# Modulation strips of the heads stage: from TensorE to VectorE

### What is the reference?

```python
for i in range(DEPTH_2):
    ...
    shift, scale, gate = jnp.split(jax.nn.silu(c) @ ada_w + ada_b, 3, axis=-1)
    shift_c, scale_c, gate_c = jnp.split(jax.nn.silu(c_ctx) @ ada_w + ada_b, 3, axis=-1)
    h = modulate(x, g_norm, shift[:, None], scale[:, None])
    hc = modulate(ctx, g_norm, shift_c, scale_c)
```

### What was edited?

The heads' strip list loses its modulation strips. Fourteen of the 16 strips are computed by VectorE in the heads stage, in halves of 4 x 128 rows, each half with a buffer and a semaphore of its own; two more move to the merge stage, which now has ten. TensorE sums all 24 in one form: four matmuls on the sums that VectorE left in `ada_acc`. The tables say after which tile (`(it, tt)`) a half is computed or a strip summed, and with which split strip a half is loaded. Some small tiles get other addresses.

```diff
-HEAD_STRIPS = ("q", "v", "ff", "ada", "ada", "fb", "i", "ada", "ada", "ga")
+HEAD_STRIPS = ("q", "v", "ff", "fb", "i", "ga")
 GATE_STRIPS = ("u|gb", "u|gb")
 MERGE_STRIPS = ("ma", "mb", "pa", "pb")
 
 GATE_SLOT = (0, 1, None, 2, 3, None, 4, 5, None, 6, 7, None, 8, 9, 10, 11)
 
-HEAD_ADA, HEAD_SUM = {(1, 1): 3, (2, 0): 4, (5, 0): 7, (6, 0): 8}, {(2, 0): 3, (2, 1): 4, (5, 1): 7, (6, 1): 8}
-
-
-MERGE_ADA = {(0, 6): (0, 0), (0, 7): (0, 1), (1, 1): (1, 0), (1, 2): (1, 1), (1, 3): (2, 0), (1, 4): (2, 1), (1, 5): (3, 0),
-             (1, 6): (3, 1), (2, 1): (4, 0), (2, 2): (4, 1), (2, 3): (5, 0), (2, 4): (5, 1), (2, 5): (6, 0), (2, 6): (6, 1),
-             (3, 1): (7, 0), (3, 2): (7, 1)}
-MERGE_SUM = {(1, 1): 0, (1, 4): 1, (1, 6): 2, (2, 0): 3, (2, 4): 4, (2, 6): 5, (3, 0): 6, (3, 4): 7}
-MERGE_LOAD = {(1, 0): 0, (1, 1): 1, (1, 2): 2, (2, 0): 3, (2, 1): 4, (2, 2): 5, (3, 0): 6, (3, 1): 7}
-N_ADA = 8
+
+
+N_HEAD_ADA, N_ADA = 14, 24
+HEAD_ADA = {(0, 2): (0,), (0, 3): (1,), (0, 4): (2,), (0, 5): (3,), (0, 6): (4,), (0, 7): (5,), (0, 8): (6,), (0, 9): (7,),
+            (0, 10): (8, 9), (1, 7): (10, 11, 12, 13), (1, 9): (14,), (1, 10): (15,), (2, 7): (16, 17, 18, 19), (2, 9): (20,),
+            (2, 10): (21,), (3, 7): (22, 23, 24, 25), (3, 9): (26,), (3, 10): (27,)}
+HEAD_SUM = {(0, 5): 0, (0, 7): 1, (0, 9): 2, (0, 10): 3, (1, 0): 4, (1, 9): 5, (1, 10): 6, (1, 11): 7, (2, 9): 8, (2, 10): 9,
+            (2, 11): 10, (3, 9): 11, (3, 10): 12, (3, 11): 13}
+HEAD_LOAD = {2: (0, 1), 4: (2, 3), 5: (4, 5), 6: (6, 7), 7: (8, 9), 8: (10, 11), 12: (12,), 13: (13, 14, 15, 16),
+             14: (17,), 18: (18,), 19: (19, 20, 21, 22), 20: (23,), 24: (24,), 25: (25, 26, 27)}
+MERGE_ADA = {(0, 6): 28, (0, 7): 29, (1, 1): 30, (1, 2): 31, (1, 3): 32, (1, 4): 33, (1, 5): 34, (1, 6): 35, (2, 1): 36,
+             (2, 2): 37, (2, 3): 38, (2, 4): 39, (2, 5): 40, (2, 6): 41, (3, 0): 42, (3, 1): 43, (3, 2): 44, (3, 3): 45,
+             (3, 4): 46, (3, 5): 47}
+MERGE_SUM = {(1, 1): 14, (1, 4): 15, (1, 6): 16, (2, 0): 17, (2, 4): 18, (2, 6): 19, (3, 0): 20, (3, 3): 21, (3, 5): 22,
+             (3, 7): 23}
+MERGE_LOAD = {(1, 0): 14, (1, 1): 15, (1, 2): 16, (2, 0): 17, (2, 1): 18, (2, 2): 19, (3, 0): 20, (3, 1): 21, (3, 2): 22,
+              (3, 3): 23}
...
-        cT = at("cT", [P, 2 * KT + 32], F32, region(192))
-        ada_sb = [at(f"ada_sb{n}", [P, STRIP], F32, b) for n, b in enumerate((r_s + 10 * KB,))]
-        ada_w = at("ada_w", [P, 2, 2048], F32, r_y)
-        ada_acc = at("ada_acc", [P, 2, STRIP], F32, r_s + 16 * KB)
-
-        def ada_mid(ph, it, s):
-
-            return ada_sb[0]
-
-        pick2 = at("pick2", [P, 2], F32, region(32))
+        cT = at("cT", [P, 2 * KT], F32, region(64))
+        ada_half_w = [at(f"ada_half{n}", [P, KT // 2, STRIP], F32, b) for n, b in enumerate((r_s + 4 * KB, r_yb + 8 * KB))]
+        ada_strip_w = at("ada_strip", [P, 2, 2048], F32, r_y)
+        ada_acc = [at(f"ada_acc{n}", [P, 2, STRIP], F32, r_s + b * KB) for n, b in enumerate((10, 16))]
+
...
-                    kinds = (tuple(ph.strips[s - 2:s]) if s >= 2 else
-                             tuple(ph.strips[-2:] if not (isinstance(it, int) and it == 0) else ph.last)[s:] + tuple(ph.strips[:s]))
-                    splits = sum(k != "ada" for k in kinds)
-                    if kinds[0] == "ada":
-                        sp.wait_ge(s_ada, ph.a(it, s) - (2 - splits) + 1)
-                    else:
-                        sp.wait_ge(s_lo, ph.k(it, s) - splits + 1)
+                    sp.wait_ge(s_lo, ph.k(it, s) - 1)
                 for dst, part in src:
                     sp.dma_start(dst, part).then_inc(s_raw[s % 2], 16 * (2 // len(src)))
 
+            def ada_cols(n):
+                return (ada0 if n < 12 else ada1)[:, :, n % 12 * STRIP:(n % 12 + 1) * STRIP]
+
+            def ada_loads(k):
+                for i in HEAD_LOAD.get(k, ()):
+                    h = i % 2
+                    if i >= 2:
+                        sp.wait_ge(s_ada, 8 * (i - 1))
+                    sp.dma_start(ada_half_w[h][:, :, :], ada_cols(i // 2)[:, h * KT // 2:(h + 1) * KT // 2, :]).then_inc(s_aw[h], 16)
+
             def heads_it(it, s0=0):
                 for s, kind in list(enumerate(HEAD_STRIPS))[s0:]:
-                    if kind == "ada":
-                        n = heads.a(it, s)
-                        src = (ada0 if n < 12 else ada1)[:, :, n % 12 * STRIP:(n % 12 + 1) * STRIP]
-                    else:
-                        src = w_in[:, :, it * STRIP + IN[kind]:(it + 1) * STRIP + IN[kind]]
+                    src = w_in[:, :, it * STRIP + IN[kind]:(it + 1) * STRIP + IN[kind]]
                     load(heads, it, s, [(k_of(raw, s % 2), src)])
+                    ada_loads(heads.k(it, s))
 
...
+                    ada_loads(gates.k(it, s))
...
-                        if n == 0:
+                        if n == N_HEAD_ADA:
                             sp.wait_ge(s_yal, KT)
-                        if n >= 2:
-                            sp.wait_ge(s_ada, merge.a0 + 16 * (n - 1))
-                        sp.dma_start(k_of(ada_w, n % 2), ada1[:, :, (4 + n) * STRIP:(5 + n) * STRIP]).then_inc(s_aw[n % 2], 16)
+                        if n >= N_HEAD_ADA + 2:
+                            sp.wait_ge(s_ada, 16 * (n - 1))
+                        sp.dma_start(k_of(ada_strip_w, n % 2), ada_cols(n)).then_inc(s_aw[n % 2], 16)
...
-            def ada_part(ph, it, s, bank):
-                act.wait_ge(s_ada, ph.a(it, s) + 1)
-                nc.scalar.activation(ada_mid(ph, it, s)[:, :], ps[:, bank, 0:STRIP], ACT.Copy).then_inc(s_adasb, 1)
-
-            def ada_out(ph, it, s, bank):
-                act.wait_ge(s_adasum, ph.a(it, s) + 1)
-                nc.scalar.activation(ada[:, bass.ds(4 * ph.a(it, s), 4)], ps[:, bank, STRIP:STRIP + 4],
-                                     ACT.Copy).then_inc(s_adaev, 1)
+            def ada_out(n):
+                act.wait_ge(s_adasum, n + 1)
+                nc.scalar.activation(ada[:, 4 * n:4 * n + 4], ps[:, 7, STRIP:STRIP + 4], ACT.Copy).then_inc(s_adaev, 1)
 
...
-                        if (s, j) in HEAD_SUM:
-                            ada_out(heads, it, HEAD_SUM[s, j], 6 + heads.j(HEAD_SUM[s, j]) % 2)
-                        if (s, j) in HEAD_ADA:
-                            if first and s == 1:
-                                act.wait_ge(s_wsum, 1)
-                                nc.scalar.activation(ws_sum[:, :, :].rearrange("p g s -> p (g s)"), ps[:, 4:6, :].rearrange("p a s -> p (a s)"),
-                                                     ACT.Copy).then_inc(s_wsum, 1)
-                            ada_part(heads, it, HEAD_ADA[s, j], 6 + heads.j(HEAD_ADA[s, j]) % 2)
+                        if (it, tt) in HEAD_SUM:
+                            ada_out(HEAD_SUM[it, tt])
...
+            def ada_half(i):
+
+                n, half = i // 2, i % 2
+                if n < N_HEAD_ADA:
+                    dve.wait_ge(s_aw[half], 16 * (n + 2))
+                    w, acc = ada_half_w[half], ada_acc[0]
+                else:
+                    dve.wait_ge(s_aw[n % 2], 16 * (N_HEAD_ADA + (n - N_HEAD_ADA) // 2 + 2))
+                    w, acc = k_of(ada_strip_w, n % 2)[:, half * KT // 2:(half + 1) * KT // 2, :], ada_acc[1]
+                if i == 0:
+                    dve.wait_ge(s_setup, 2)
+                for x in range(KT // 2):
+                    k = half * KT // 2 + x
+                    if k == KT - 1 and n:
+                        dve.wait_ge(s_adasum, n)
+                    for o in range(2):
+                        part, c = ps[:, 6, o * STRIP:(o + 1) * STRIP], cT[:, 2 * k + o:2 * k + o + 1]
+                        if n or k:
+                            dve.wait_ge(s_ada, 16 * n + 2 * k + o - 1)
+                        if k == 0:
+                            v.tensor_scalar(part, w[:, x, :], c, None, ALU.mult).then_inc(s_ada, 1)
+                        else:
+                            v.scalar_tensor_tensor(part if k < KT - 1 else acc[:, o, :], w[:, x, :], c, part,
+                                                   ALU.mult, ALU.add).then_inc(s_ada, 1)
...
+                        for i in HEAD_ADA.get((it, tt), ()) if (kind, j) != ("fb", 1) else ():
+                            ada_half(i)
...
+                        for i in HEAD_ADA.get((it, 2 * x + 1), ()):
+                            ada_half(i)
...
-            def ada_strip(ph, it, s, bank):
-                a = ph.a(it, s)
-                pe.wait_ge(s_raw[s % 2], 16 * ph.n(it, s) + 32 - 16 * (s % 2))
-                free = a - 1 if ph is heads else a
-                if free > 0:
-                    pe.wait_ge(s_adaev, free)
-                w = k_of(raw, s % 2)
-                for k in range(KT):
-                    q = k % 4 * 32
-                    last = mm(ps[q:q + 32, bank, 0:STRIP], cT[:, 2 * k:2 * k + 32], w[:, k, :], start=(k < 4), stop=(k >= 4))
-                last.then_inc(s_ada, 1)
-
```

(89 more changed lines are left out.)

### Where does the old version spend its time?

The page is one execution under the profiler, slowest core; times in us unless marked ns, Lnnn a source line. Parts: engine busy times, 40 slices in busy tenths (PEclk is TensorE's granted clock), DMA queues, the critical chain, the costliest instruction groups (busy, mean ns, idle before and its releaser), DMA issues.

```text
span 1578.5 us, 21777 instructions
## 1 busy us (share of the span) xinstructions
PE 1512.4 (96%) x8776; PEld 1233.6 (78%) x8776; DVE 760.2 (48%) x1430; ACT 651.2 (41%) x1061; POOL 534.7 (34%) x472
## 2 busy tenths in 40 slices
PE   6999999999898999999999999999998989999997
PEld 5788988888777888888778987766786866666676
DVE  2338268274388225542465314777325445444423
ACT  6334243332432342223540315777415325555652
POOL 3344233323134384436342232433431330111231
PEclk9999999999999999999999999999998999999999
DMA  5533324234112145443212110210111220000111
GB/s 188 174 107 107 107 80 134 81 105 136 28 54 80 54 167 180 140 154 107 94 54 80 54 62 1 75 25 18 39 48 50 67 54 11 10 21 28 31 51 54
DMA packets 129315, 122.72 MB, mean 78 GB/s; under 512 B 11348, under 2 KB 125152, under 8 KB 129216
## 3 DMA queue, kind: packets, MB, share of 16 engines
q1 hardware_dynamic: 128960, 121.26, 24.4%
q10 hardware_dynamic: 256, 0.07, 0.0%
HBM read 116.87 MB, written 2.10 MB: 75 GB/s over the span
## 4 chain that ended last, share of the span: by engine, by line
PE 82%; DVE 11%; ACT 3%; issue 1%; POOL 1%; DMA 0%; ACTq 0%; DVEq 0%
PE ps L2059 10%; PE ps L2061 9%; PE ps L2060 9%; PE ps L2526 4%; PE ps L2547 3%; PE ps L2374 3%; PE ps L2536 3%; PE ps L2272 3%; PE ps L2271 2%; PE ps L2273 2%; PE ps L2365 2%; PE ps L2106 2%; PE ps L2134 2%; PE ps L2527 2%; PE ps L2051 2%; PE ps L2052 2%
## 5 line engine op out<-in xcount | busy, mean ns | idle before, releaser
L1157 POOL TENSOR_TENSOR w_lo<-raw,w_hi 128x512 fp32r<-128x512 f32 x320 | 419.8, 1343 | 757.6 <-ACT w_hi L668 699.3
L2059 PE MATMUL ps<-h_hi,w_hi 128*128 128x512 f32 x632 | 252.9, 400 | 4.1 <-POOL w_lo L1157 2.5
L2060 PE MATMUL ps<-h_lo,w_hi 128*128 128x512 f32 x632 | 246.9, 391 | 0.0
L2061 PE MATMUL ps<-h_hi,w_lo 128*128 128x512 f32 x632 | 246.9, 391 | 0.0
L668 ACT ACTIVATE w_hi<-raw 128x2048 fp32r<-128x2048 f32 (+1 forms) x77 | 145.5, 1889 | 131.6 <-PE ps L2061 49.0
L2059 PEld LDWEIGHTS ps<-h_hi,w_hi 128*128 128x128 f32 x632 | 119.5, 189 | 33.0 <-issue 6.3
L2061 PEld LDWEIGHTS ps<-h_hi,w_lo 128*128 128x128 f32 x632 | 119.1, 188 | 25.5
L2060 PEld LDWEIGHTS ps<-h_lo,w_hi 128*128 128x128 f32 x632 | 119.6, 189 | 23.2
L1948 DVE CUSTOM_DVE_ANT_0 prob_b<-ps,no_mask 128x768 f32<-128x768 f32 x64 | 61.0, 954 | 72.7 <-PE ps L2527 72.7
L1099 ACT ACTIVATE pT_b<-ps 128x512 f32<-128x512 f32 x96 | 52.1, 594 | 71.3 <-PE ps L2536 71.2
L2051 PE MATMUL ps<-w_hi,h_hi 128*128 128x256 f32 x256 | 73.7, 288 | 0.0
(11 more groups left out here) (450 smaller groups left out, 3391.9 us busy)
## 6 DMA issues: line engine op xcount, KB each, us to landing
raw<-in_w_in_dram SPq DMA_DIRECT2D x32, 1024.0 KB
raw<-in_ada_w_dram SPq DMA_DIRECT2D x16, 1024.0 KB
raw<-in_a_w_in_dram SPq DMA_DIRECT2D x10, 1024.0 KB
raw<-in_w_in_dram SPq DMA_DIRECT2D x16, 512.0 KB
ada_w<-in_ada_w_dram SPq DMA_DIRECT2D x8, 1024.0 KB, 6.1
raw<-in_b_w_in_dram SPq DMA_DIRECT2D x5, 1024.0 KB
raw<-in_w_proj_a_dram SPq DMA_DIRECT2D x4, 1024.0 KB
raw<-in_w_proj_b_dram SPq DMA_DIRECT2D x4, 1024.0 KB
```

The costliest lines, as they stand in the source:

```text
L1157: last = nc.gpsimd.tensor_tensor(w_lo[:, ph.w(s), p], raw[:, s % 2, p], w_hi[:, ph.w(s), p].bitcast(F32), ALU.subtract)
L2059: mm(ps[:, j, :], wh[:, k, c], xh[:, k, :], start=(k == 0), stop=False)
L2060: mm(ps[:, j, :], wh[:, k, c], xl[:, k, :], start=False, stop=False)
L2061: last = mm(ps[:, j, :], wl[:, k, c], xh[:, k, :], start=False, stop=(k == KT - 1))
```

### How fast was the old version?

| | |
|---|---|
| median of 3 executions | 1588.09 us (1581.19 to 1589.34) |
| the profiled execution's own time | 1580.69 us |
| its span | 1578.5 us |
| TensorE (PE) busy | 1512.4 us, 96% of the span |
| TensorE busy from 300 to 360 us | 59.48 us |
| VectorE (DVE) busy | 760.2 us, 48% |
| ScalarE (ACT) busy | 651.2 us, 41% |
| GpSimd (POOL) busy | 534.7 us, 34% |
| chain of waits that ended last | PE 82%, DVE 11%, ACT 3% |
| mean DMA rate | 78 GB/s |

### Faster or slower?

Change in run time: +0.94%.

The changed kernel is slower. Its median is 1599.86 us (1592.93 to 1605.0, 11 runs) against 1581.71 us (1580.78 to 1589.34, 11 runs) of the kernel before; the ratio is 1.0094, 95% interval 1.0075 to 1.0112. The profiled execution's span grew from 1578.5 to 1594.7 us, by 16.2 us. The 11 executions of the kernel before lie in two groups, 1580.8 to 1581.7 us (6) and 1587.0 to 1589.3 us (5), and its only trace is one of the lower group (1580.69 us).

What follows compares the result with a forecast made beforehand. TensorE was taken to bound the kernel: -17.1 - 8.1 + 15.2 = -10.0 us, with some 2 us of slips counted as likely. From 1588.09 us the forecast was 1580 us, range 1570 to 1593 us.

Steps and rivals of the forecast that it cites:

- the 17.1 us that were to pay for the change: TensorE, heads: the 16 modulation strips removed from its queue, about 1.07 us a strip, 17.1 us in all.
- The two strips moved into the merge stage fit under its tiles: Merge stage: VectorE's work for the two strips moved there was claimed to fit under the tiles; no separate size given.
- The sums cost TensorE 15.2 us for 16 strips: TensorE: added sums in the merge stage's form, priced from 7.6 us for 8 strips, so 15.2 us for 16.
- What leaves TensorE's queue leaves the time, -10.0 us: TensorE, busy 59.48 of 60 us from 300 to 360 us: removed work shortens the time, unless it waits for VectorE; -10.0 us.
- the terms of the sum for the heads: TensorE: strips removed -17.1 us, their partition sums removed -8.1 us, new sums for 16 strips +15.2 us.
- VectorE's added 91 us fit into its gaps: VectorE, heads: 28 halves of 3.3 us, 91 us, fit where it waited; four take 13 of 19.14 us ahead of v_tok.
- The strongest way to the other side: Heads: a late fourth half delays v_tok by 8 us in three iterations, 24 us against 10 us, giving about 1602 us.

### Why was the prediction wrong?

The forecast was 1580 us, a gain of 8 us; measured was a ratio of 1.0094, a loss of about 15 us. The main cause is ScalarE's order at the end of the merge stage, which the forecast had not looked at; the second is where the sums stand in the heads; and of the 17.1 us that were to pay for the change, at least 6.4 us had never been on the limiting engine. The forecast also set out from 1588.09 us, the median of three executions; over 11 the kernel before has a median of 1581.71 us, so 1580 us in itself was not the gain of 8 us that it seemed.

- **The two strips moved into the merge stage fit under its tiles.** This step failed. It was true of VectorE, but with ten strips there the last sum stands after the last tile, and ScalarE must copy it out. ScalarE stood 11.66 us before that 0.17 us copy, with 5.1 us of due work behind it, and the stretch from the transposes of x_again to those of c_tok took 22.8 instead of 14.4 us. With only that copy issued later, the stretch took 14.5 us and the kernel 1589.56 us, ratio 1.0016 instead of 1.0094. This is the main cause of the slowdown: 8.4 of the 16.2 us by which the profiled span grew. (The span of that run was only 4.2 us shorter, as the gates stage and the part behind c_tok took 4.6 us more; why is open.) The Trainium skill ("Perfetto Trace Analysis", section "Tensor Engine Instruction (MATMUL, LD_WEIGHTS)") calls ScalarE and VectorE "strict FIFO"; the trace agrees, as ready copies waited 11.66 us behind one that was not.

- **The sums cost TensorE 15.2 us for 16 strips.** The size was right: 23.1 us for 24 strips in the trace, 0.96 us each. Their place was not priced, and that step failed: the forecast compared each half with a gap of VectorE, and not with the sum on TensorE that waits for it. The three sums after tile 11 of the later iterations waited 0.4, 2.0 and 2.0 us for a half that VectorE does after tile 10. With the first two moved one tile on, the three waits together were 0.4 us, one stretch at the low clock fewer stood ahead of the gates stage, that stage began 5.8 us earlier, and the ratio was 1.0045.

- **What leaves TensorE's queue leaves the time, -10.0 us.** This step failed, and it carried the forecast. TensorE was busy 59.48 of 60 us, but in the first tiles of each later iteration VectorE's attention chain was almost as long, and the strips filled the slack. Without them TensorE waits: for tot_a 5.5 us instead of 0.7, for vs 2.2 us instead of none (both are tiles that VectorE writes and TensorE reads next). The chain is at its longest where GpSimd splits a strip: there two multiplications on the way to tot_a took 3.48 us before the change and 3.49 us after it, where they take 1.29 us elsewhere (last section). With 6.4 us of idle matmuls put back where the strips of tiles 3 and 4 had been, the kernel took 1595.76 us, not more than without them (1597.12 and 1599.86 us). Of the 17.1 us that left TensorE, at least 6.4 were thus worth nothing. Even with the copy and the two sums both put later, the gates stage begins only 1.5 us earlier than before, where the terms of the sum for the heads (-17.1 - 8.1 + 14 x 0.95) gave 11.9 us. The 10.4 us between the two are found in the trace of that run: from 100 us to the gates stage TensorE's waits are 13.5 us against 5.6 in the kernel before, 7.9 us more; three stretches at a low clock cost about 1.7 us each, 5.1 us; and in the first 100 us TensorE stood idle 2.1 us less (busy 86.15 against 84.04 us). That is 10.9 us, near the 10.4. These are readings of two traces; no run separated them.

- **VectorE's added 91 us fit into its gaps.** This held. The four halves ended 1.75 us ahead of v_tok, where 6 us to spare had been expected. The strongest way to the other side, a late fourth half, did not happen, although its load did come 3.22 us late: waits for v_tok rose only from 1.6 to 2.6 us. With 12 of each strip's 16 operations cut to 8 columns, which took 43 of the 92 us away, the time stayed the same (ratio 0.9973 against 0.997, both with the copy and the two sums put later).

With both repairs (the last copy issued later, two sums one tile on) the changed kernel takes 1580.87 us, ratio 0.997 (0.9953 to 0.9986), and the repairs gave back 15 us of span (1594.7 against 1579.7 us). What the idea itself is worth stays open: by the ratio about 5 us, but the kernel before took 1579.98 to 1588.58 us in that comparison, and against its one trace (span 1578.5 us) nothing is gained.

### What carries over to other kernels?

A small result has three places: where it is computed, where it is summed, and where it is copied out. Each is an entry in some engine's list, and the last, a copy of 0.17 us on an engine at 41%, cost 8.4 us because work stood behind it. When a change moves items to the end of a stage, look at what every engine that touches them has to do next.

A busy share of 59.48 of 60 us does not tell that an engine is the limit. If another engine's chain of the same tiles is as long, work taken away comes back as waits. Look at how late the partner is where the work stands: here it ended within 0.3 us of TensorE (three waits for tot_a of 0.2 us each), and the 6.4 us of work removed there were worth nothing.

### What did the runs show of the hardware?

The clock fell in stretches where it had not fallen before. These are windows of the kernel after (length, busy PE, PEld, DVE, ACT, POOL, then the granted clock, DMA share, GB/s):

```profile
250.00:254.00 4.00, 4.00 (x15) 3.45 (x15) 3.19 (x8) 1.20 (x3) 0.00 (x0) 0.59 0.71 245
308.00:312.00 4.00, 4.00 (x15) 3.39 (x14) 2.73 (x3) 1.84 (x2) 2.24 (x2) 0.59 0.37 120
359.00:363.00 4.00, 4.00 (x17) 3.63 (x17) 2.96 (x6) 0.48 (x1) 0.00 (x0) 0.57 0.79 266
```

The kernel before was granted 1.00 in all three. A mean of 0.59 is most of the 4 us at 1.2 GHz and the rest at 2.4 GHz, and 4 x (1 - 0.59) = 1.6 us of full-speed work is missing. Each followed a wait of TensorE of 1.8 to 2.0 us; ahead of the first it was this one:

```profile
248.68 2.75 PE L2085 MATMUL ps<-q_two,k_two 128*128 128x128 f32 x16 [1.84 <-DVE tot_a L1372]
```

But such a wait does not settle it. With both edits in, TensorE waits for tot_a just as long (5.5 us in three, the longest 1.8), and the clock stays at full behind each; behind the one at 247.6 us the window is this:

```profile
250.00:254.00 4.00, 4.00 (x19) 3.27 (x19) 4.00 (x9) 2.96 (x3) 0.00 (x0) 1.00 0.45 159
```

In that kernel the clock fell once in each iteration instead, at 190, 296 and 402 us, at the same place each time. The windows of that run:

```profile
190.00:196.00 6.00, 6.00 (x24) 4.88 (x24) 1.96 (x6) 3.21 (x5) 0.00 (x0) 0.72 0.59 173
296.00:302.00 6.00, 6.00 (x23) 4.88 (x23) 2.01 (x6) 3.21 (x5) 0.00 (x0) 0.72 0.54 175
402.00:408.00 6.00, 6.00 (x23) 4.87 (x23) 2.06 (x6) 3.21 (x5) 0.00 (x0) 0.72 0.63 175
```

That is 6 x (1 - 0.72) = 1.7 us each. TensorE had not waited there; what stood ahead were one-column matmuls, of the sum and of the attention's statistics, 24 records in a row:

```profile
293.91 0.94 PE L2061 MATMUL ps<-ones,ada_acc 128*128 128x1 f32 x8
294.72 1.93 PE L2120 MATMUL ps<-ones,q_two 128*128 128x1 f32 x16
```

In the kernel before, the statistics stood alone (1.8 us), and the clock stayed at 1.00 from 100 to 412 us. But the new sum beside them does not settle it either. The changed kernel has the same 24 records in iteration 2, and matmuls at full speed (0.40 us) behind them, with a granted clock of 1.00 from 296 to 302 us:

```profile
296.29 0.95 PE L2059 MATMUL ps<-ones,ada_acc 128*128 128x1 f32 x8
297.09 1.93 PE L2118 MATMUL ps<-ones,q_two 128*128 128x1 f32 x16
298.88 0.49 PE L2045 MATMUL ps<-h_hi,w_hi 128*128 128x512 f32 x1
299.20 0.40 PE L2046 MATMUL ps<-h_lo,w_hi 128*128 128x512 f32 x1
```

So the same rows were followed by a fall in one kernel and by none in the other; what decides it, no run here shows. The Trainium skill ("TensorE: Matmul & The Clock Gate", section "What's actually happening") says that the throttled state is the default and activity releases it; the trace agrees as far as the clock stood at 1.00 through the nearly unbroken work of the kernel before (309.15 of 312 us busy), and it adds that rows counted as busy can be followed by a fall.

VectorE slowed down beside GpSimd. In the kernel after, two multiplications of 128x512 on VectorE (L1367) took 1.29 us ahead of GpSimd's split of a strip and 3.49 us under it, and a single one 1.78 us:

```profile
235.67 1.29 DVE L1367 TENSOR_TENSOR q_two<-q_two,tot_a 128x512 f32<-128x512 f32 x2
242.02 6.46 POOL L1136 TENSOR_TENSOR w_lo<-raw,w_hi 128x512 fp32r<-128x512 f32 x4 [14.05 <-ACT w_hi L660]
242.16 1.78 DVE L1367 TENSOR_TENSOR kb<-kb,tot_b 128x512 f32<-128x512 f32 x1
243.87 3.49 DVE L1367 TENSOR_TENSOR q_two<-q_two,tot_b 128x512 f32<-128x512 f32 x2
247.28 1.35 DVE L1372 TENSOR_TENSOR tot_a<-tot_b 128x32 f32<-128x32 f32 x2
```

The wait of 1.84 us for tot_a at 248.68 us stands right behind these rows. The kernel before has such slow rows too (3.48 us for two at 245.60 us, under a split that began at 245.01 us), so the change did not bring them; what the chain would take without them was not tried. The modulation operations, whose running sum lies in PSUM, were not slowed: the twelve that began at 272.21 us, most of them under another split of GpSimd (270.78 to 276.36 us), took 4.79 us, 0.40 us each.

Matmuls with 32 columns of weights overlap four at a time: 16 records of 385 ns took 1.07 us. They are cheap to keep, and correspondingly little is won by removing them.
